# A second mixer whose norms, gates and gelu go by exp and log, and whose stick heads go by two sigmoids and a running product

## The edit

The head norms become exp(-0.5 ln(x)) on ScalarE, and VectorE's reciprocal goes. The gates become 1/(1+exp(-x)), with the reciprocal on VectorE, and the gelu's tanh becomes an exp and a reciprocal. One table set that holds exp and ln is loaded by hand at the start of the stage. The stick heads take two sigmoids, of -z and of z, which is one set change and one change back per head; VectorE runs a product in place of a sum and multiplies, so the absolute value, the log, the last exp and all of GpSimd's work go. The stick scores use 128 rows, half of them zeros in the query tile, in place of 64.

```diff
--- before.py
+++ after.py
@@ -28,6 +28,7 @@
 D = 1024
 KD = D // P
 EPS = 1e-6
+EXP_LN_SET = 6
 NEG = -1e30
 
 H1 = 8
@@ -2550,7 +2551,10 @@
         s_xw = g.sem("f2_shared_bank_written")
         s_xe = g.sem("f2_shared_bank_read")
         s_nn = g.sem("f2_head_normed")
-        s_rc = g.sem("f2_root_inverted")
+        s_rl = g.sem("f2_head_log_ready")
+        s_ml = g.sem("f2_kc_log_ready")
+        s_gx = g.sem("f2_gate_odds_ready")
+        s_rc = g.sem("f2_gates_inverted")
         s_ms = g.sem("f2_kc_mean_square")
         s_rt = g.sem("f2_kc_root")
         s_nd = [g.sem(f"f2_head_moved{i}") for i in range(4)]
@@ -2572,12 +2576,9 @@
         s_oc = g.sem("f2_cmp_values_added")
         s_oh = g.sem("f2_pair_high_ready")
         s_ol = g.sem("f2_pair_low_ready")
-        s_br = g.sem("f2_sb_positive_part_ready")
-        s_bx = g.sem("f2_sb_exp_ready")
-        s_bl = g.sem("f2_sb_log_ready")
-        s_bp = g.sem("f2_sb_softplus_ready")
-        s_bc = g.sem("f2_sb_sums_ready")
-        s_be = g.sem("f2_sb_exponents_ready")
+        s_bx = g.sem("f2_sb_fail_ready")
+        s_bl = g.sem("f2_sb_break_ready")
+        s_bc = g.sem("f2_sb_products_ready")
         s_bw = g.sem("f2_sb_weights_ready")
         s_bt = g.sem("f2_sb_turned")
         s_bq = g.sem("f2_sb_turned_copied")
@@ -2590,8 +2591,8 @@
         s_oa = g.sem("f2_out_piece_added")
         s_wc = g.sem("f2_cmp_second_weights_loaded")
         s_un = g.sem("f2_cmp_windows_ready")
-        s_th = g.sem("f2_cmp_tanh_in")
-        s_tg = g.sem("f2_cmp_tanh_out")
+        s_th = g.sem("f2_cmp_gelu_in")
+        s_tg = g.sem("f2_cmp_gelu_exp_ready")
         s_ge = g.sem("f2_cmp_gelu_ready")
         s_kn = g.sem("f2_kc_normed")
         s_ce = g.sem("f2_cmp_exponents_ready")
@@ -2683,17 +2684,6 @@
             pool.dma_start(kcT[DH:DH + 2, :], io["const_alibi_c"]).then_inc(s_w1, 16)
             pool.dma_start(mk[:], io["const_cmp_mask"]).then_inc(s_w1, 16)
 
-            def softplus(j):
-                pool.wait_ge(s_xe, bank_read(SB0 + PERIOD * j + 6))
-                if j:
-                    pool.wait_ge(s_bt, NT * j)
-                nc.gpsimd.tensor_scalar(su[:], z[:], 0.0, None, ALU.max).then_inc(s_br, 1)
-                pool.wait_ge(s_br, j + 1)
-                pool.wait_ge(s_bl, j + 1)
-                nc.gpsimd.tensor_tensor(la[:], la[:], su[:], ALU.add).then_inc(s_bp, 1)
-
-            for j in range(H_SB):
-                softplus(j)
 
         @block.tensor
         def _(pe):
@@ -2790,8 +2780,8 @@
                     pe.wait_ge(s_ea, act_evacuated(tile - 1))
                     pe.wait_ge(s_ed, dve_evacuated(tile))
                 bank_free(k)
-                rows, n = slice(j % 2 * DH, j % 2 * DH + DH), (t + 1) * P
-                nc.tensor.matmul(g.ps[:, 4, 0:n], sbq[rows, j // 2 % 2, t * P:t * P + P], sbk[rows, j // 2 % 2, 0:n], start=True, stop=False)
+                n = (t + 1) * P
+                nc.tensor.matmul(g.ps[:, 4, 0:n], sbq[:, j % 2, t * P:t * P + P], sbk[:, j // 2 % 2, 0:n], start=True, stop=False)
                 nc.tensor.matmul(g.ps[:, 4, t * P:n], g.identb[:], g.mask[:, 1, 384:512], start=False, stop=True).then_inc(s_xw, 1)
 
             def stick_turn(k, j, t):
@@ -2938,6 +2928,10 @@
 
         @block.scalar
         def _(act):
+            def load_exp_ln(act):
+                act.add_instruction(mybir.InstLoadActFuncSet(name=nc.get_next_instruction_name(), act_func_set_id=EXP_LN_SET,
+                                                             ins=[], outs=[]))
+
             def high(q):
                 loaded = sum(len(columns(i)) for i in range(min(2 * (q // 2) + 2, len(TILES))))
                 act.wait_ge(s_raw[q % 2], 16 * (loaded + max(0, q // 2 + 1 - CHUNKS // 4)))
@@ -2954,9 +2948,12 @@
                     return
                 act.wait_ge(s_ch, 4 * (i // 2) + 3 + i % 2)
                 if kind == "sbq":
-                    if n == 2:
-                        act.wait_ge(s_xe, bank_read(SB0 + PERIOD + 6))
-                    nc.scalar.mul(sbq[:, n % 2, :], src, DH ** -0.5).then_inc(s_ea, 1)
+                    if n:
+                        act.wait_ge(s_xe, bank_read(SB0 + PERIOD * (2 * n - 1) + 6))
+                    else:
+                        act.wait_ge(s_cd, 1)
+                    nc.scalar.mul(sbq[0:DH, 0, :], src[0:DH], DH ** -0.5)
+                    nc.scalar.mul(sbq[DH:P, 1, :], src[DH:P], DH ** -0.5).then_inc(s_ea, 1)
                 elif kind == "kvc":
                     nc.scalar.copy(kv[0:DH, 0, 1:S + 1], src[0:DH])
                     nc.scalar.copy(kv[DH:P, 1, 0:S], src[DH:P]).then_inc(s_ea, 1)
@@ -2979,12 +2976,13 @@
                 act.wait_ge(s_cd, 1)
                 if n:
                     act.wait_ge(s_nn, n)
-                nc.scalar.activation(rt[:], g.ps[:, 4, :], ACT.Sqrt, bias=gn[:, 4:5]).then_inc(s_xe, 1)
-
-            def gate_logits(k):
-                act.wait_ge(s_xw, bank_read(k))
-                nc.scalar.activation(gates[:], g.ps[:, 4, 0:12 * NT].rearrange("p (t c) -> p t c", t=NT),
-                                     ACT.Sigmoid).then_inc(s_xe, 1)
+                nc.scalar.activation(rt[:], g.ps[:, 4, :], ACT.Ln, bias=gn[:, 4:5]).then_inc(s_xe, 1)
+                act.wait_ge(s_xe, bank_read(FOLLOW_SLOT[i]))
+                nc.scalar.activation(rt[:], rt[:], ACT.Exp, scale=-0.5).then_inc(s_rl, 1)
+
+            def gate_odds(k):
+                act.wait_ge(s_xe, bank_read(k))
+                nc.scalar.activation(gates[:], gates[:], ACT.Exp, scale=-1.0).then_inc(s_gx, 1)
 
             def soft_exp(u):
                 n = unit(u)[2] * P
@@ -3024,22 +3022,15 @@
                 src = g.ps[:, 4, 0:(t + 1) * P]
                 act.wait_ge(s_xw, bank_read(k))
                 if j >= 1:
-                    act.wait_ge(s_be, NT * j)
-                nc.scalar.copy(z[:, packed(t)], src)
-                nc.scalar.activation(la[:, packed(t)], src, ACT.Abs).then_inc(s_xe, 1)
-
-            def stick_first_exp(j):
+                    act.wait_ge(s_bw, NT * j)
+                nc.scalar.copy(z[:, packed(t)], src).then_inc(s_xe, 1)
+
+            def stick_odds(j):
                 act.wait_ge(s_xe, bank_read(SB0 + PERIOD * j + 6))
-                nc.scalar.activation(la[:], la[:], ACT.Exp, scale=-1.0).then_inc(s_bx, 1)
-
-            def stick_log(j):
+                nc.scalar.activation(la[:], z[:], ACT.Sigmoid, scale=-1.0).then_inc(s_bx, 1)
                 act.wait_ge(s_bx, j + 1)
-                nc.scalar.activation(la[:], la[:], ACT.Ln, bias=1.0).then_inc(s_bl, 1)
-
-            def stick_exp(j, t):
-                act.wait_ge(s_be, NT * j + t + 1)
-                w = su[:, packed(t)]
-                nc.scalar.activation(w, w, ACT.Exp).then_inc(s_bw, 1)
+                nc.scalar.activation(z[:], z[:], ACT.Sigmoid).then_inc(s_bl, 1)
+                load_exp_ln(act)
 
             def store_stick(pair):
                 act.wait_ge(s_bo, NT * (2 * pair + 2))
@@ -3051,10 +3042,12 @@
             def compressed(k):
                 if k == c_hid[1] + 1:
                     act.wait_ge(s_th, 1)
-                    nc.scalar.activation(hid[:, 1], hid[:, 1], ACT.Tanh, scale=0.7978845608028654).then_inc(s_tg, 1)
+                    nc.scalar.activation(hid[:, 1], hid[:, 1], ACT.Exp, scale=-2.0 * 0.7978845608028654).then_inc(s_tg, 1)
                 if k == c_kc + 1:
                     act.wait_ge(s_ms, 1)
-                    nc.scalar.activation(ms[:, 2:3], ms[:, 1:2], ACT.Sqrt).then_inc(s_rt, 1)
+                    nc.scalar.activation(ms[:, 2:3], ms[:, 1:2], ACT.Ln).then_inc(s_ml, 1)
+                    act.wait_ge(s_ml, 1)
+                    nc.scalar.activation(ms[:, 3:4], ms[:, 2:3], ACT.Exp, scale=-0.5).then_inc(s_rt, 1)
                 if k == c_s + 1:
                     act.wait_ge(s_ce, 1)
                     nc.scalar.activation(cp[:], cp[:], ACT.Exp).then_inc(s_cx, 1)
@@ -3070,7 +3064,7 @@
                 if k in STICK_SLOT:
                     stick_copy(k, *STICK_SLOT[k][1:])
                 if k == FOLLOW_SLOT[TILES.index(("gates", 0))]:
-                    gate_logits(k)
+                    gate_odds(k)
                 for i in NORMS:
                     if k == FOLLOW_SLOT[i]:
                         root(i)
@@ -3088,13 +3082,7 @@
                     if k == split_slot(q):
                         high(q)
                 for j, _ in stick_at(k, (7,)):
-                    stick_first_exp(j)
-                for j, _ in stick_at(k, (8,)):
-                    stick_log(j)
-                for j, at in stick_at(k, (11, 12, 13)):
-                    if at == 0:
-                        stick_exp(j, 0)
-                    stick_exp(j, at + 1)
+                    stick_odds(j)
                 for j, _ in stick_at(k, (18,)):
                     if j % 2:
                         store_stick(j // 2)
@@ -3140,9 +3128,7 @@
                 at = NORMS.index(i)
```

(52 more changed lines are left out.)

## The computation

```python
def rms_norm_2(x, g):
    xf = x.astype(jnp.float32)
    y = xf * lax.rsqrt(jnp.mean(xf * xf, axis=-1, keepdims=True) + RMS_EPS)
    return (y * g.astype(jnp.float32)).astype(x.dtype)
...
def stick_breaking_mixer(qkv):
    '''qkv (B,S,3,H_SB,dh) -> (B,S,H_SB,dh); strictly causal, no positional encoding.'''
    S = qkv.shape[1]
    dt = qkv.dtype
    scale = HEAD_DIM ** -0.5
    q, k, v = qkv[:, :, 0], qkv[:, :, 1], qkv[:, :, 2]
    kpos = jnp.arange(S)

    def block(n):
        t0 = n * Q_BLOCK
        t = t0 + jnp.arange(Q_BLOCK)
        qb = lax.dynamic_slice_in_dim(q, t0, Q_BLOCK, axis=1)
        z = jnp.einsum('bqhd,bshd->bhqs', qb, k).astype(jnp.float32) * scale
        causal = kpos[None] < t[:, None]
        log_beta = jax.nn.log_sigmoid(z)
        log_fail = jnp.where(causal, jax.nn.log_sigmoid(-z), 0.0)
        after = lax.cumsum(log_fail, axis=3, reverse=True) - log_fail
        a = jnp.where(causal, jnp.exp(log_beta + after), 0.0)
        return jnp.einsum('bhqs,bshd->bqhd', a.astype(dt), v)
...
def second_block(x, ...):
    ...
        h = rms_norm_2(x, norm_mix[l])
        proj = h @ w_in[l]
        a_q, a_kv, a_g, b_qkv, c_qkv = jnp.split(proj, PROJ_SPLITS, axis=-1)
        o_a = nsa_mixer(a_q..., a_kv..., a_g..., ...)   # heads normed by rms_norm_2, gates sigmoid(a_g), gelu in the compressed keys
        o_b = dilated_mixer(b_qkv..., ...)              # heads normed by rms_norm_2, three softmaxes merged
        o_c = stick_breaking_mixer(c_qkv.reshape(B, S, 3, H_SB, HEAD_DIM))
        cat = jnp.concatenate([o_a..., o_b..., o_c...], axis=-1)
        x = x + cat @ w_out[l]
        h = rms_norm_2(x, norm_mlp[l])
        x = x + jnp.square(jax.nn.relu(h @ w_up[l])) @ w_down[l]
```

## Baseline

| | |
|---|---|
| time, median of 3 | 2053.51 us (2052.11 to 2054.5) |
| span of the profiled execution, to set beside its own time (one of those above) | 2048.1 us |
| granted TensorE clock, mean over the span | 0.952 |
| TensorE busy over the span | 1875.5 us (92%) |
| VectorE busy | 1287.6 us (63%) |
| ScalarE busy | 1028.1 us (50%) |
| GpSimd busy | 660.0 us (32%) |
| the chain that ended last | TensorE matmuls of the last stage, 9% of the span |
| table loads of ScalarE in the second mixer (1300 to 1680 us) | 29 of 1283 ns each |

### One profiled run, no edit

The page is one execution under the profiler, slowest core; times in us unless marked ns, Lnnn a source line. Parts: engine busy times, 40 slices in busy tenths (PEclk is TensorE's granted clock), DMA queues, the critical chain, the costliest instruction groups (busy, mean ns, idle before and its releaser), DMA issues. The chain is left out here.

```text
span 2048.1 us, 28547 instructions
## 1 busy us (share of the span) xinstructions
PE 1875.5 (92%) x8812; PEld 1462.0 (71%) x8814; DVE 1287.6 (63%) x1494; ACT 1028.1 (50%) x1359; POOL 660.0 (32%) x526
## 2 busy tenths in 40 slices
PE   7988998997989999999999956899798879999999
PEld 3774665677868888888888834676465558888887
DVE  4673664446879999999999955564556652333332
ACT  3222444422258888888888833453655432222221
POOL 0896991000026666666666612110011100000000
PEclk9999999998889999999999977998899979999999
DMA  8755552123269999999999954332110023231321
GB/s 303 187 165 165 152 140 66 56 93 119 103 221 367 377 388 370 382 383 379 379 369 371 364 221 125 85 83 58 42 37 21 11 65 111 86 119 62 103 91 73
DMA packets 162992, 373.42 MB, mean 182 GB/s; under 512 B 35611, under 2 KB 72810, under 8 KB 154466
## 3 DMA queue, kind: packets, MB, share of 16 engines
q1 hardware_dynamic: 143954, 328.48, 46.0%
q0 software_dynamic: 18960, 43.91, 6.9%
HBM read 356.19 MB, written 29.23 MB: 188 GB/s over the span
## 5 line engine op out<-in xcount | busy, mean ns | idle before, releaser
L108 DVE TENSOR_TENSOR split_low_half<-exp_raw,split_low_half 128x2048 fp32r<-128x2048 f32 x101 | 230.1, 2290 | 32.7 <-ACT split_low_half L2071 32.7
L108 DVE TENSOR_TENSOR split_high_half<-exp_raw,split_high_half 128x2048 fp32r<-128x2048 f32 x96 | 218.6, 2290 | 27.3 <-ACT split_high_half L2071 27.2
L2071 ACT CAST split_low_half<-exp_raw 128x2048 fp32r<-128x2048 f32 x98 | 186.4, 1917 | 23.9 <-PEq L85 18.5
L102 PE MATMUL ps<-split_low_half,xgT 128*128 128x512 f32 x768 | 188.6, 399 | 3.4 <-DVE xgT L108 3.2
L102 PE MATMUL ps<-split_high_half,xgT 128*128 128x512 f32 x768 | 187.8, 397 | 1.1 <-issue 1.1
L2071 ACT CAST split_high_half<-exp_raw 128x2048 fp32r<-128x2048 f32 x96 | 182.5, 1917 | 2.5 <-PE ps L102 2.2
L102 PE MATMUL ps<-h4T,w_up_parts 128*128 128x512 f32 x768 | 176.8, 393 | 4.1 <-DVE w_up_parts L108 4.1
L102 PE MATMUL ps<-w_down_parts,hidden_parts 128*128 128x512 f32 x768 | 174.4, 390 | 0.0
L102 PEld LDWEIGHTS ps<-h4T,w_up_parts 128*128 128x128 f32 x768 | 146.0, 190 | 34.8 <-ACT w_up_parts L162 4.4
L1971 POOL DMA_INDIRECT xg<-h_rows,row_index x63 | 133.4, 2117 | 109.8 <-issue 82.5
L102 PEld LDWEIGHTS ps<-split_low_half,xgT 128*128 128x128 f32 x768 | 144.2, 191 | 34.4 <-issue 4.0
(11 more groups left out here) (453 smaller groups left out, 3564.6 us busy)
## 6 DMA issues: line engine op xcount, KB each, us to landing
exp_raw<-in_w_exp_gate SPq DMA_DIRECT2D x130, 512.0 KB, 6.2
exp_raw<-in_w_exp_up SPq DMA_DIRECT2D x130, 512.0 KB, 9.9
exp_raw<-in_w_exp_down SPq DMA_DIRECT2D x64, 1024.0 KB, 9.8
w_up_raw<-in_w_up SPq DMA_DIRECT2D x15, 1024.0 KB, 5.2
w_down_raw<-in_w_down SPq DMA_DIRECT2D x15, 1024.0 KB, 5.1
xg<-in_w_in SPq DMA_DIRECT2D x42, 256.0 KB, 3.3
gate_cols<-in_w_mod POOLq DMA_DIRECT2D x18, 512.0 KB, 4.6
exp_raw<-y_rows SPq DMA_DIRECT2D x9, 1024.0 KB, 14.2
```

Of the source, the lines that this page charges most:

```text
L102: mm = nc.tensor.matmul(out, left[a], right[b], start=start and i == 0, stop=stop and i == 2)
L108: return nc.vector.tensor_tensor(dst, x, high.bitcast(F32), ALU.subtract)
L2071: nc.scalar.copy(dst, src).then_inc(s_hi[kind], 1)
```

## Forecast, written ahead of the run

The prediction took TensorE as the bound in the second mixer: 15 us of its 40 idle and 8 us of half-clock time return, 23 us in all, giving 2030 us, within 2008 to 2047.

## Timing with the edit

Faster: a run takes 1.6% less time than it did.

The changed kernel took 2020.95 us (median of 4, 2017.97 to 2022.95) against 2054.01 us of the kernel before (median of 4, 2052.11 to 2058.2): a ratio of 0.9838, 95% interval 0.982 to 0.9857, that is 33 us less. The profiled execution took 2022.39 us and its span is 2020.3 us; 27.8 us of span went. The code of the experts and of the last stage is as it was.

The account below looks back on a forecast made before the run.

Parts of the forecast that it names:

- TensorE sets the pace, and only what it waited for returns: Second mixer: VectorE loses 30 and ScalarE about 36 us, neither the bound; 15 us of TensorE's 40 us idle return.
- second term: TensorE in the second mixer: 8 us return from the half-clock time that follows its gaps.
- Reciprocals and loads: Second mixer: nine reciprocals, 30.1 us, leave VectorE; 16 table loads, 20.5 us, leave ScalarE; no separate share of the gain.
- The wait that the prediction showed: At 1448 us TensorE waits 3.25 us for squares behind three table loads; twelve matmuls then take 5.29 us, not 2.99.
- GpSimd's leaving: Stick heads: GpSimd's two steps per head leave the chain, but nobody waited for them.
- The strongest way to a slower end: Stick heads: two sigmoids between table loads, or reloads at every log and exp, stall TensorE 5 us a head: about 2060 us.

## Looking back

### Why the prediction was right

It said 2030 us, within 2008 to 2047, and 84% for faster; the kernel takes 2020.95 us, 33 us less than the kernel before. Differences in us are given here, as in all of this part, as differences of ratios to the kernel before, times 2050 us, since the kernel before was measured anew beside each run.

**The main cause** is the shorter norm of the heads, and the largest part of it that a run shows alone is VectorE's reciprocal. With nothing but the nine reciprocals (3.34 us each) put back into the changed kernel, it took 2034.94 us, 18 of the 33 us won; the bounds of the intervals leave 9 to 28 us. With 18 table loads around the ln and exp of the norms put back as well it took 2041.41 us, 27 of the 33. That is somewhat more than the norms alone lost: the kernel before had 29 loads in the stage, 7 of them at the roots and a part of the others behind them.

**TensorE sets the pace, and only what it waited for returns.** So it was. In the stretch from the first stick score to the MLP's norm, VectorE lost 40 us and ScalarE 30 us of work (the prediction said 30 and 36), and the stretch became 31 us shorter, from 382.4 to 351.5. TensorE's idle time went from 41.7 to 24.4 us, 17 us where the prediction estimated 15. Its busy time went from 341 to 328 us for as many matmuls, 14 us. The prediction's second term, 8 us of matmuls at the lower clock behind gaps, is a part of this. The granted clock of the four stretches (0.98, 0.88, 0.98, 0.88 before; 0.98, 0.96, 0.94, 0.92 after) makes about 46 us at the lower of its two levels, half the speed, before and 34 after; by that estimate the clock gave back some 6 us. The other 8 us of busy time are in no term of the prediction, and no run here shows where they come from. The two estimates were not worked out from single waits, so that they came this near is in part luck.

**Reciprocals and loads were counted as one thing.** The prediction added the work that leaves both engines and gave no share to either. They are not alike. The loads alone, 23.1 us of ScalarE's time put back, made 3.5 us, which can't be told from nothing, while 30.1 us of reciprocals made 18. The reciprocal stands inside a ring: there is one root tile, so ScalarE's next root waits until VectorE has inverted and multiplied. With the reciprocals back, ScalarE stood still 22.9 us in five such waits, against 4.1 us in two in the changed kernel and 17.6 us in four in the kernel before. How that reaches TensorE is shown only in part: its idle time rose by 8 us, of which 2.6 us are waits for VectorE's copies of head columns, behind the reciprocals in VectorE's list (5.1 us in the kernel before, none in the changed one). The Trainium skill ("ScalarE: Activation LUTs", "What ACT_TABLE_LOAD costs") gives about 1283 ns for a load whatever the set; the traces agree, 1283 ns in every group of loads.

**The wait that the prediction showed is not the one that paid most.** It took as its example 3.25 us for the squares of one norm, behind three table loads. That wait is gone in the changed kernel. At the same norm it was absent with the reciprocals put back, 0.51 us with the loads, 0.53 us with both, and 2.35 us when the old stick heads were put back too. Over the stretch, TensorE's waits for squares went from 7.4 to 3.1 us; they were 3.3 us with the reciprocals back and 6.1 us with the loads back. So the reciprocals, the larger part of the gain, work by another way than this wait.

**GpSimd's leaving was said to be worth nothing.** Its steps were not without effect on VectorE: the 32 gated scalings took 21.9 us in the kernel before and 14.3 without GpSimd's passes, and this is most of why VectorE lost 40 us of work and not the 30 of the reciprocals. Whether it is worth time stays open. With the old stick heads put back alone, and the scalings at 24.0 us, the kernel took 2012.28 us, no slower than the changed one; but 12 table loads left ScalarE in the same run. With reciprocals and loads back in the norms, putting the old heads in too, with 12 loads in them, took it from 2041.41 to 2055.94 us (2049.18 us for the kernel before, beside both). The two pairs differ in the norms and in the loads of the heads, and no run parts the two. Norms and heads so add up to 41 us, more than the 33 won: the parts are not independent, and the kernel with all of them put back has two loads more than the kernel before.

**The strongest way to a slower end was real, and small.** The prediction feared that two sigmoids between two table loads, about 5.1 us in one piece on ScalarE, would stall TensorE by 5 us a head. The piece is 5.2 us long, and at the first head TensorE waited 2.55 us for squares behind it and then ran thirteen matmuls in 5.13 us. With the old heads, which need no load when exp and ln share a set, the stretch was 6.9 us shorter in one profile, about 1 us a head, and TensorE's waits for squares fell to 0.3 us. In whole times the intervals overlap (0.9817 against 0.9838), so that the new stick heads cost anything is likely but not shown; no gain of theirs shows beside the shorter norms and the one table set.

**Open:** whether the padding of the stick scores is worth some us (0.9887 without it, against 0.9838, intervals overlapping), whether loads and reciprocals together cost more than their sum, and whether GpSimd's passes cost time where norms are slow.

### What to carry to other kernels

Where engines with ordered lists hand a small tile round, price a removed step by the waits in that ring, not by its length or by an engine's busy share: 30 us of reciprocals were worth 18 us, 23 us of table loads on the next engine 3.5, not told from nothing. Put the parts of such a change back one by one: the wait that catches the eye in the profile (3.25 us for squares) was not the way in which the largest part paid. A second table set that saves passes may cost more than the passes, since its loads and its work come in one piece ahead of what other engines wait for; here that is likely, at about 1 us a head, and not shown. And look at busy time as well as at idle time: 17 us of idle time went, and 14 us of TensorE's busy time with it, some 6 of them by the clock.

### What the runs showed of the hardware

A VectorE instruction that meets a GpSimd pass can stand until that pass ends. With the old stick heads put back, this scaling of 128x128 took 3.02 us, against 0.345 us at its shortest:

```profile
1473.96 3.02 DVE L3186 TENSOR_SCALAR mod<-mod,soft_small,nsa_gates 128x128 f32<-128x128 f32 x1
```

GpSimd's pass of that moment began at 1473.47 and ended within 0.1 us of it:

```profile
1473.47 3.44 POOL L2694 TENSOR_SCALAR sb_sums<-mod 128x1280 f32<-128x1280 f32 x1 [43.45 <-ACT mod L3041]
```

The Trainium skill ("SBUF — State Buffer", "Who interferes with whom") states that VectorE, in its modes that use two ports, and GpSimd contend for a shared pair of ports, which the one that issues first holds for its whole instruction while the other is fully blocked. The trace agrees with the block: 3.02 us, over with GpSimd's 3.44 us pass, which began first. In which mode the scaling ran no run shows.

VectorE's reciprocal of 128x512 takes 3.34 us, where the multiply of the same tile takes 0.74 and ScalarE's exp of it 0.63 us: with the ln in the root's place, the inverse by exp takes a fifth of the reciprocal's time, on another engine.
